# Making the rest parts of rounded weight tiles on GpSimd instead of VectorE, in a one-core decoder step

**Trace summary.** One profiled execution on the slowest core, in us unless ns is written; L12 is line 12 of the kernel. 1 busy time (PEld: TensorE's weight loads), 2 busy tenths in 40 slices (PEclk: granted clock), 3 DMA queues, 4 the chain that ended last, 5 costly groups with the idle time before them and its releaser, 6 DMA issues.

```text
span 1506.3 us, 19089 instructions
## 1 busy us (share of the span) xinstructions
PE 1391.5 (92%) x7600; PEld 805.9 (53%) x7600; DVE 596.8 (40%) x1031; ACT 227.8 (15%) x367; POOL 40.8 (3%) x56
## 2 busy tenths in 40 slices
PE   7999998899999999999989999999999999997996
PEld 6888887799853333333333333333333333333995
DVE  5689643544442323222222322232223222325864
ACT  2000155633300000000000000000000000003652
POOL 0000000000000000000000000000000000000000
PEclk9999999999998999999999999999999999999998
DMA  9553230254439999999999999999999999999341
GB/s 392 215 207 131 112 120 1 85 196 172 165 140 421 421 422 421 422 421 423 422 422 422 422 422 422 422 422 422 422 422 422 422 422 422 422 422 374 140 140 58
DMA packets 67176, 481.08 MB, mean 319 GB/s; under 512 B 7680, under 2 KB 7712, under 8 KB 9520
## 3 DMA queue, kind: packets, MB, share of 16 engines
q1 hardware_dynamic: 66816, 478.93, 77.6%
q0 software_dynamic: 320, 1.59, 0.3%
HBM read 478.09 MB, written 3.48 MB: 320 GB/s over the span
## 4 chain that ended last, share of the span: by engine, by line
PE 52%; DMA 41%; DVE 3%; ACT 2%; issue 2%; SPq 1%; DVEq 0%; ACTq 0%
DMA ring<-in_w_up_dram 40%; PE ps L588 16%; PE ps L780 13%; PE ps L643 4%; PE ps L802 4%; PE ps L644 4%; PE ps L645 4%; PE ps L813 2%; DVE hT L1474 1%; SPq L450 1%; PE ps L597 1%; PE ps L729 1%; PE ps L730 1%; PE ps L670 0%; DVE z_lo L1126 0%
## 5 line engine op out<-in xcount | busy, mean ns | idle before, releaser
L780 PE MATMUL ps<-ring,xwin 128*64 128x512 f32 x1984 | 452.7, 597 | 41.2 <-DMA ring<-in_w_up_dram 41.2
L1474 DVE TENSOR_TENSOR hT<-hT,ps 128x1056 f32<-128x1056 f32 x128 | 160.4, 1254 | 377.1 <-PE ps L813 376.1
L780 PEld LDWEIGHTS ps<-ring,xwin 128*64 128x64 f32 x1984 | 146.6, 136 | 300.8 <-issue 257.3
L802 PE MATMUL ps<-ring,hid 128*64 128x512 f32 x1024 | 231.5, 605 | 16.6 <-DVE hid L1456 16.6
L588 PE MATMUL ps<-xT,ring 128*128 128x264 f32 x1024 | 233.8, 391 | 3.4 <-DVE xT L1126 3.4
L588 PEld LDWEIGHTS ps<-xT,ring 128*128 128x128 f32 x1024 | 197.4, 193 | 38.5 <-issue 3.8
L802 PEld LDWEIGHTS ps<-ring,hid 128*64 128x64 f32 x1024 | 71.7, 139 | 152.6 <-issue 131.6
L813 PE MATMUL ps<-S,ysb 64*128 64x264 f32 x1024 | 148.3, 408 | 1.3 <-issue 0.8
L813 PEld LDWEIGHTS ps<-S,ysb 64*128 64x128 f32 x1024 | 88.4, 186 | 110.9 <-issue 102.3
L1046 ACT ACTIVATE sgl<-ps 64x512 f32<-64x512 f32 x32 | 18.9, 589 | 607.8 <-PE ps L780 607.8
L1466 DVE COPY ysb<-ps 128x512 f32<-128x512 f32 x32 | 22.1, 692 | 192.2 <-PE ps L802 192.2
(11 more groups left out here) (270 smaller groups left out, 1005.7 us busy)
## 6 DMA issues: line engine op xcount, KB each, us to landing
ring<-in_w_gate_dram SPq DMA_DIRECT2D x128, 1024.0 KB, 23.4
ring<-in_w_up_dram SPq DMA_DIRECT2D x128, 1024.0 KB, 25.4
ring<-in_w_down_dram SPq DMA_DIRECT2D x128, 1024.0 KB, 24.3
ring<-in_w_in_dram SPq DMA_DIRECT2D x32, 1024.0 KB, 7.8
ring<-in_w_out_dram SPq DMA_DIRECT2D x16, 1024.0 KB, 4.9
ring<-in_w_pg_dram SPq DMA_DIRECT2D x16, 1024.0 KB, 5.0
hT<-in_x_dram SPq DMA_DIRECT2D x4, 528.0 KB, 5.3
out_y_dram<-hg SPq DMA_DIRECT2D x4, 528.0 KB, 2.9
```

The costliest lines, as they stand in the source:

```text
L780: mm = pe.matmul(ps[part * WIN:(part + 1) * WIN, 0, :], window(k), weights(2 * j + part)[:, kk * F:(kk + 1) * F], start=(k == 0), stop=(k ...
L802: mm = pe.matmul(ps[half * WIN:(half + 1) * WIN, 2 + b, :], hid[:, t, :], weights(8 + t)[:, q * 512:(q + 1) * 512], start=(t == 0), stop=( ...
L1474: dve.tensor_tensor(group(hT, g), group(hT, g), ps[:, bank:bank + 4, 0:TOK].rearrange("p (h k) t -> p h k t", h=2), ALU.add)\
```

**Old kernel.**

- median of 3 runs: 1506.41 us (1506.15 to 1509.16)
- the profiled execution: its own time, its span: 1508.1 us, 1506.3 us
- TensorE busy: 1391.5 us (92%)
- VectorE busy: 596.8 us (40%)
- ScalarE busy: 227.8 us (15%)
- GpSimd busy: 40.8 us (3%)
- VectorE's subtractions of weight tiles (L1264), 32: 73.1 us, 2287 ns each
- ScalarE's roundings of weight tiles (L947), 32: 61.0 us, 1906 ns each

**Computes.**

```python
xn = rmsnorm(h, norm1_g[l])
proj = xn @ w_in[l] + b_in[l]
...
h = h + jnp.concatenate([c, r_out], axis=-1) @ w_out[l]
h = h + hier_moe(rmsnorm(h, norm2_g[l]), w_grp[l], b_grp[l], w_rt[l], b_rt[l],
                 w_gate[l], w_up[l], w_down[l])
gate = jax.nn.sigmoid(rmsnorm(h, ple_norm_g[l]) @ w_pg[l] + b_pg[l])
h = h + gate * (p[l] @ w_ple[l])
...
return rmsnorm(h, final_g), ...
```

**Modification.** The subtractions of tiles 3 to 15 and 16 to 31 go from VectorE's program into GpSimd's, with the same operands and the same semaphores. Tiles 0 to 2 stay on VectorE. In GpSimd's program the first 13 stand behind the small constants that it makes after the second tile of the `w_out` product and ahead of the one that it makes after the last, and the other 16 behind the loop over the experts.

```diff
@@ gpsimd
+        def rest_weights(t):
+
+            pool.wait_ge(w_hi_ready, t + 1)
+            lo = ring_r[:, lo_slot(t), :, :].rearrange("p k c -> p (k c)")
+            hi = ring_r[:, hi_slot(t), :, :].rearrange("p k c -> p (k c)")
+            pool.tensor_tensor(lo, ring[:, lo_slot(t), :], hi.bitcast(F32), ALU.subtract).then_inc(w_lo_ready, 1)
+
+        for t in range(3, KD):
+            rest_weights(t)
+
         pool.wait_ge(acc_full, CT_PLE)
...
             pool.wait_ge(main["products"], e + 1)
             take_window(start, main)
+        for t in range(KD, 2 * KD):
+            rest_weights(t)
         pool.wait_ge(state_out, 16 * 4)
@@ vector
             if m >= 2:
                 sum_squares(m - 1, h1_squared, h1_summed)
-            if m + 3 < KD:
-                rest_weights(m + 3)
             if m:
                 rest_hp(m - 1)
...
         for g in range(4):
             add_group(E - 1, g, main, 4 * ((g + 1) % 2))
-            if g == 1:
-                rest_weights(KD)
             if g:
                 rest_z(g - 1)
             if g >= 2:
                 sum_group(g - 1)
         rest_z(3)
-        rest_weights(KD + 1)
         sum_group(3)
-        rest_weights(KD + 2)
         dve.wait_ge(table_out, 16)
...
             dve.tensor_tensor(gbuf[:, m % 2, :], ps[:, (CT_PG + m) % 3, 0:TOK], rb[:, :], ALU.mult).then_inc(scaled_out, 1)
-            if m + 3 < KD:
-                rest_weights(KD + m + 3)
             dve.wait_ge(gate_ready, m + 1)
```

**Forecast.** TensorE was taken to bound both products, leaving only the last product's start open: 4.1 us late, less 0.3 for a shorter later wait, gave +3.8. The forecast was 1510.0 us, range 1503.5 to 1513.5.

**Effect.** Slower: a run takes 0.74% more time than it did.

The kernel after takes 1518.49 us (median of 4 runs, 1517.48 to 1519.68) against 1507.05 us before (4 runs): a ratio of 1.0074, 95% interval 1.0057 to 1.0092, so about 0.7% slower.

A forecast was written before the change was run, and what follows sets the result against it.

The forecast's parts named there:

- The product with `w_out`: In the `w_out` product TensorE never idles (about 7 us per tile), so subtractions taken off VectorE buy nothing: 0 us.
- GpSimd's time for a subtraction: Each moved tile: two inputs of 2048 columns take about four times a 1.045 us one-input copy, 4.2 us.
- The start of the last product: Before the `w_pg` product: GpSimd subtractions hold VectorE's rest parts, so TensorE starts at 1397.5 us, 4.1 us late.
- a later wait, for the squares: TensorE's wait for the squares, after the last product's start, was to shorten by 0.3 us.
- The loop of the last product: In the `w_pg` product's loop subtractions run ahead of TensorE; GpSimd keeps up if one takes under 6 us: no loss.
- The exclusion: Before the last product: two-SBUF-input VectorE instructions and GpSimd subtractions exclude each other; held likelier, +3.8 us in all.
- The other side of the prediction: Before the last product: engines run side by side, chain 2.2 us and squares' wait 0.3 shorter, 1503.9 us; no separate chance.

**Why the change cost 11 us, and where the prediction went wrong.**

The prediction was 1510.0 us, with an even chance that the kernel would be slower; it took 1518.5 us, 11.4 us more than before, outside the range of 1503.5 to 1513.5.

**The main cause.** While GpSimd subtracts a weight tile (4.64 us, both inputs in SBUF), a VectorE instruction with two SBUF inputs is held until that subtraction ends: in the loop of the last product the multiplication `pleT * gbuf` and the addition `hT + pleT` took 4.51 and 4.73 us where they took 0.43 us before. Through the waits that follow from this, the last product took 8.3 us longer, and with VectorE's instructions before it held in the same way it started 4.55 us later. With GpSimd writing zeros for 4.5 us a tile instead, so busy as long but reading nothing, both took 0.43 us and the kernel 1503.98 us, 0.17% less than before (median of 21 runs; interval 0.07% to 0.27%). The Trainium skill (SBUF — State Buffer, "Who interferes with whom") states this rule, that a two-SBUF-input VectorE instruction contends with a GpSimd instruction that reads SBUF and not with one that only writes; the trace after and that run agree with both halves.

**The product with `w_out`: right.** The prediction said that handing VectorE's subtractions over buys nothing there, because TensorE never idles. From first to last matmul it took 116.7 us before and after. VectorE's only instruction with two SBUF inputs in that loop is one addition of 0.43 us a tile (`acc + sqb`). It was held there too, once for 2.77 us and on average to 0.72 us, but TensorE waits for nothing behind it within the product, and a tile of 7.2 us leaves room for 4.6. The addition `hT + ps` just before the 2.77 us one, with one input in PSUM, lay under the same subtraction and took its 0.43 us.

**GpSimd's time for a subtraction: a little low.** It was estimated at 4.2 us from a one-input copy; it is 4.64 us on average, 2.03 times VectorE's 2.29. The Trainium skill (GPSIMD Engine Reference, "Engine selection") gives about twice as slow for two inputs, and the trace agrees.

**The start of the last product: right mechanism, slightly low.** The prediction had TensorE start 4.1 us later; it was 4.55 us (17.27 against 12.72 us from the last expert's results). Counted from the start of one VectorE instruction to the start of the next, the chain lost a subtraction of 2.20 us, and its two sets of four rest parts grew under GpSimd's two subtractions from 1.62 to 4.12 us and from 1.62 to 5.87 us: 2.50 + 4.25 - 2.20 = 4.55. With only the first three `w_pg` tiles (16 to 18) on GpSimd the wait was the same 17.27 us and the kernel took 1511.08 us, 3.2 us more than the median of before (interval 1.7 to 5.6). The prediction took 0.3 us off for a later wait, for the squares; that wait did vanish, but the first tile took 0.5 us longer all the same, as the clock stayed low longer (below).

**The loop of the last product: the step that failed.** The prediction put the loop's term of the sum at nothing, on the ground that subtractions run ahead of TensorE and that GpSimd keeps up if one takes under 6 us. One took 4.64 us, and the product still became 8.3 us longer (104.9 against 96.6). The exclusion that the prediction applied to the start was not followed into the loop. There it closes a circle: GpSimd's subtraction holds VectorE's multiplication, the next subtraction slips in at its end and holds the addition behind it, the next `gbuf` stands behind it in VectorE's program and comes late, ScalarE's sigmoid waits 7.6 us for that, the next rounding stands behind the sigmoid in ScalarE's program and comes late too, and GpSimd waits 4.26 us for the rounding. The chain of work that ended last in the kernel after shows one turn (start us, us, engine, what it makes, line; pieces of under 0.1 us are left out):

```profile
1463.45 0.41 ACT gbuf L1103
1463.88 4.52 DVE pleT L1552
1468.49 4.58 issue
1473.08 0.43 DVE acc L1321
1473.53 0.44 DVE gbuf L1550
1474.00 0.52 ACT gbuf L1103
1474.52 0.41 ACT hg L1109
1474.92 0.32 ACT sqb L1112
1475.24 1.81 ACT ring_r L959
1477.12 4.57 POOL ring_r L530
```

The line of 4.58 us "issue" is the addition L1554, held from 1468.49 to 1473.08. One turn takes 13.6 us for two tiles, and TensorE needs 11.6 us. The tiles finished ahead cover this for a while; from 1453 us on TensorE waits 1.7 us in every turn, four times, 6.8 us in all. With the restart behind each wait it is more: from one matmul's start to the next these four gaps are 1.94 to 2.01 us where 0.12 us is usual, 7.5 us in all. About 0.5 us more lie at the first tile, from whose start to the matmuls that sum the squares it took 8.45 us where it had taken 7.91: TensorE's granted clock stayed at half speed (1.2 of 2.4 GHz) until 1401.8, 5.6 us after the start, against 3.3 us before the change. Why it stayed so long is open; the longer idle before it doesn't explain it, for with only the loop's tiles (19 to 31) on GpSimd TensorE sat the same 7.9 us as before the change and half speed lasted 5.2 us. The last 0.3 us are not accounted for. With only the loop's tiles moved, TensorE also had the same 6.8 us of waits in the product, and the kernel took 1515.01 us, 7.1 us more than the median of before.

**The sum.** The wait before the last product and the product itself grew by 4.55 + 8.3 = 12.9 us. The profiled executions differ by only 11.1 us because the one of after reached that wait 1.8 us earlier, a lead that it already had when the product with `w_out` began, ahead of any moved instruction. The medians differ by 11.4 us.

**The length of one instruction counts.** With each subtraction of a `w_pg` tile cut into eight of 256 columns, reading as much, the kernel took 1508.24 us, 0.11% over before (interval 0.01% to 0.21%); the addition was then held to 0.85 us.

**The other side of the prediction, engines running freely side by side at 1503.9 us.** Its condition was not met. The run with writes alone, where it was, gave 1503.98 us, but that the totals agree is in part luck: the prediction took 2.5 us off a median of 1506.41, and the run lay 3.9 us (interval 1.1 to 4.1) under a median of 1507.88. The wait before the last product did shorten by 2.2 us as forecast, from 12.7 to 10.5.

**What to carry to other kernels.**

Before work with SBUF inputs moves from VectorE to GpSimd, list VectorE's instructions with two SBUF inputs that run beside it, and charge each with the length of one whole GpSimd instruction, here 4.6 us on a 0.43 us addition. Then follow the engines that wait for the late one, in program order, until the circle closes: an engine that is busy for less than a tile's time (4.64 of 5.8 us) can still set the pace, since it waits itself for what it delays. If the work must move, cut it into short instructions (here that brought the loss down from 11 us to under 1, not to a gain), or keep it to stretches in which nothing urgent waits for VectorE, as in the product with `w_out`.

**What was not expected of the hardware.**

- GpSimd gets in between two VectorE instructions that are issued back to back: the second subtraction began at 1388.61 us, in the middle of four rest parts that ran from 1387.76, and held the rest of them until 1393.41.
- With whole tiles the cost runs nearly one way: held VectorE instructions grew tenfold, and GpSimd's subtractions lasted from 4.53 us to 4.83 us at most. In pieces it runs both ways: a piece of 0.72 us took up to 1.75 us.
- A held instruction counts as busy: VectorE showed 75.59 us busy in 89.30 us of the last product, where nearly the same instructions (55 against 57) take 22.41 us of 80.63 us beside GpSimd's writes, so some 53 us are waiting. In a profile this contention looks like a slow instruction and not like idle time; a longest duration ten times the median of the same line (4561 against 435 ns for the multiplication) gives it away.
- A subtraction of 256 columns takes GpSimd 0.72 us at the least, so eight take 5.8 us where one of 2048 columns takes 4.6: by this estimate some 0.17 us for each further instruction.
